# Neighbourhood attention: scaling, maximum and reciprocal of two heads in one VectorE instruction each

**Profiler page.** The page is one execution under the profiler, slowest core; times in us unless marked ns, Lnnn a source line. Parts: engine busy times, 40 slices in busy tenths (PEclk is TensorE's granted clock), DMA queues, the critical chain, the costliest instruction groups (busy, mean ns, idle before and its releaser), DMA issues.

```text
span 2175.3 us, 30937 instructions
## 1 busy us (share of the span) xinstructions
PE 2082.4 (96%) x12848; PEld 1446.7 (67%) x12848; DVE 951.1 (44%) x1918; ACT 554.9 (26%) x1040; POOL 9.3 (0%) x16
## 2 busy tenths in 40 slices
PE   8999999999999999999997999999898999999987
PEld 7876779998877789999985744443333644444333
DVE  6899735552743345566437522222112522222212
ACT  2124224331135133344236311111112311111111
POOL 0000000000000000000000000000000000000000
PEclk9999999999999999999998999999999999999999
DMA  6445664446444664443224899999999899999996
GB/s 278 155 155 232 251 252 155 173 174 271 155 155 159 267 252 159 189 155 145 100 95 161 336 422 426 425 426 427 428 424 427 361 423 424 427 424 429 426 424 255
DMA packets 50078, 621.20 MB, mean 286 GB/s; under 512 B 5552, under 2 KB 5680, under 8 KB 12080
## 3 DMA queue, kind: packets, MB, share of 16 engines
q1 hardware_dynamic: 49824, 619.51, 69.9%
q10 hardware_dynamic: 144, 0.13, 0.0%
HBM read 618.57 MB, written 1.05 MB: 285 GB/s over the span
## 4 chain that ended last, share of the span: by engine, by line
PE 74%; DMA 16%; DVE 7%; ACT 2%; issue 1%; SPq 0%; DVEq 0%; ACTq 0%
PE bank L688 21%; PE bank L1383 12%; DMA ring<-in_experts 9%; PE bank L1406 7%; DMA arena<-in_experts 6%; PE sums L908 3%; PE sums L907 3%; PE sums L906 3%; PE bank L906 3%; PE bank L908 3%; PE bank L907 3%; PE sums L1416 2%; PE bank L1055 2%; PE bank L1057 2%; PE bank L1056 2%; DVE wide L2071 2%
## 5 line engine op out<-in xcount | busy, mean ns | idle before, releaser
L688 PE MATMUL bank<-h,ring 128*128 128x256 f32 x1568 | 344.5, 381 | 0.0
L688 PEld LDWEIGHTS bank<-h,ring 128*128 128x128 f32 x1568 | 296.8, 190 | 46.6 <-issue 6.1
L2303 DVE TENSOR_TENSOR ring_split<-ring,arena_split 128x2048 fp32r<-128x2048 f32 x64 | 144.2, 2289 | 150.2 <-ACT arena_split L1688 150.0
L2776 DVE TENSOR_TENSOR wide<-bank,wide 128x256 f32<-128x256 f32 x64 | 27.2, 425 | 383.4 <-ACT wide L1879 383.4
L2783 DVE SCALAR_TENSOR_TENSOR scratch_split<-bank,small,wide_split 128x512 fp32r<-128x512 f32 x64 | 48.0, 751 | 272.3 <-ACT wide_split L1887 272.3
L1688 ACT ACTIVATE arena_split<-ring 128x2048 fp32r<-128x2048 f32 x64 | 119.3, 1906 | 157.4 <-PE sums L908 144.1
L1383 PE MATMUL bank<-ring,h 128*64 128x512 f32 x640 | 143.5, 595 | 9.8 <-DMA ring<-in_experts 9.8
L906 PE MATMUL bank<-h_split,arena_split 128*128 128x256 f32 x512 | 146.0, 285 | 1.5 <-DVE scratch_split L2325 1.5
L908 PE MATMUL sums<-smax_split,ring_split 128*128 128x256 f32 x512 | 145.2, 284 | 0.0
L907 PE MATMUL sums<-smax_split,arena_split 128*128 128x256 f32 x512 | 145.2, 284 | 0.0
L906 PE MATMUL sums<-smax_split,arena_split 128*128 128x256 f32 x512 | 145.2, 284 | 0.0
(11 more groups left out here) (401 smaller groups left out, 3568.1 us busy)
## 6 DMA issues: line engine op xcount, KB each, us to landing
ring<-in_stream SPq DMA_DIRECT2D x99, 2048.0 KB, 7.7
ring<-in_experts SPq DMA_DIRECT2D x96, 2048.0 KB, 29.0
arena<-in_experts SPq DMA_DIRECT2D x72, 2048.0 KB, 26.8
arena<-in_experts SPq DMA_DIRECT2D x22, 1024.0 KB, 23.8
stat<-in_experts SPq DMA_DIRECT2D x22, 512.0 KB, 24.6
scratch<-in_experts SPq DMA_DIRECT2D x22, 512.0 KB, 26.4
extra<-in_experts SPq DMA_DIRECT2D x2, 2048.0 KB, 20.8
arena<-in_stream SPq DMA_DIRECT2D x1, 2048.0 KB, 29.4
```

Of the source, the lines that this page charges most:

```text
L688: mm = pe.matmul(dst, a, b, start=(first and i == 0), stop=(i == len(terms) - 1))
L2303: dve.tensor_tensor(split["ring"][:, slot, 2048 * part:2048 * part + 2048], v, HI[("up", "down")[part]][:, j % 2, :].bitcast(F32), ALU.sub ...
```

**Starting point.**

| what | value |
|---|---|
| median of 3 runs | 2179.52 us |
| span of the profiled execution | 2175.3 us |
| TensorE, VectorE, ScalarE busy over the span | 2082.4, 951.1, 554.9 us |
| attention stage, 1143 to 1187 us: TensorE, VectorE, ScalarE busy | 31.39, 35.23, 29.59 us of 44.00 |
| the same stretch: granted TensorE clock, bytes moved | 0.84, 120 GB/s |
| 1130 to 1143 us and 1187 to 1200 us: granted clock | 1.00 and 1.00 |
| first attention instruction of VectorE (L2498) | starts at 1143.20 us |
| first matmul of the projection behind the attention (L1055) | starts at 1191.65 us |
| ScalarE's Exp (L1853), two of them one pair apart | start at 1177.53 and 1181.38 us |
| bytes moved from about 1200 us to the end | 420 to 430 GB/s, DMA busy 0.9 or more |

**Computes.**

```python
s_win = jnp.einsum('bhcqd,bhrckd->bhcqrk', q_r, k_blk)      # q is scaled by 64 ** -0.5
s_win = s_win + bias
s_win = jnp.where(col_ok[:, :, None, :], s_win, -jnp.inf)
s_ctx = jnp.einsum('bhcqd,bhld->bhcql', q_r, k_ctx)
p = jax.nn.softmax(jnp.concatenate([s_win, s_ctx], axis=-1), axis=-1)
o = p[..., :n_win] @ v_blk + p[..., n_win:] @ v_ctx
...
y = jnp.concatenate([y_ret, y_na], axis=-1) @ w_out
```

**Change tried.** The four PSUM banks become one tensor, so that two neighbouring banks can be read by one instruction. VectorE handles a pair at a time: one scaling of both grid parts with the bias, one scaling of both context parts, one maximum, one negation, one reciprocal. The masks of the biases of two heads stand together after the maximum of a pair, and the low part of a result (`yn_low`) stands behind the pair and no longer between its units. ScalarE now scales both units of the pair before, and then takes both exponentials.

```diff
+        bank_row = stack.enter_context(nc.psum_tensor("bank", [P, 4, 512], F32))
+        banks = [bank_row[:, i, :] for i in range(4)]
...
+            fills["n"] += fills["n"] % 2
             for pair in range(8 + 3):
...
-                S.wait(act, "inverted", "na", u)
+                S.wait(act, "inverted", "na", u // 2)
...
+                if 1 <= pair < 9:
+                    na_scale(2 * pair - 2)
+                    na_scale(2 * pair - 1)
                 for u in (2 * pair, 2 * pair + 1):
                     if u < 16:
-                        S.wait(act, "row_max", "na", u)
+                        if u % 2 == 0:
+                            S.wait(act, "row_max", "na", pair)
                         ins = act.activation(na_row(u), na_row(u), ACT.Exp, bias=na_stat(u, 0), accum_out=na_stat(u, 2))
                         S.give(ins, "exps", "na", u)
-                    if 1 <= u < 17:
-                        na_scale(u - 1)
...
+            for pair in range(8 + 1):
+                if pair < 8:
+                    us = (2 * pair, 2 * pair + 1)
+                    hd, t = na_unit(us[0])
+                    for u in us:
+                        take(dve, "s", "na", u)
+                        if u >= 6:
+                            S.wait(dve, "filled", "t", "na", u - 6)
...
+                    both = bank_row[:, at // 2 * 2:at // 2 * 2 + 2, :]
+                    s = na_rows(pair)
                     e0 = 2 - 2 * t
+                    dve.scalar_tensor_tensor(out=s[:, :, 0:T], in0=both[:, :, 0:T], scalar=float(HD) ** -0.5,
+                                             in1=W2["nbias"][:, hd:hd + 2, e0 * GRID:(e0 + 4) * GRID], op0=ALU.mult, op1=ALU.add)
+                    ins = dve.tensor_scalar(s[:, :, T:2 * T], both[:, :, T:2 * T], float(HD) ** -0.5, None, ALU.mult)
...
+                    link(dve.tensor_reduce(na_stats(pair, 0), s, AX.X, ALU.max))
+                    S.give(dve.tensor_scalar(na_stats(pair, 0), na_stats(pair, 0), -1.0, None, ALU.mult), "row_max", "na", pair)
+                if pair % 2 == 1 and pair < 7:
+                    mask_bias(pair + 1)
+                    mask_bias(pair + 2)
+                if pair >= 1:
+                    S.wait(dve, "exps", "na", 2 * pair - 1)
+                    S.give(dve.reciprocal(na_stats(pair - 1, 2), na_stats(pair - 1, 2)), "inverted", "na", pair - 1)
+                if pair == 1:
                     ab_low(C_ABOUT, 1, 1)
+                if pair == 2:
                     ab_low(C_ABOUT + 1, 0, 0)
+                if pair in (5, 7):
+                    yn_low((pair - 5) // 2)
```

More of the change, by code:

```diff
@@ L315, in two_blocks_kernel @@
         norm_cols = sb("norm_cols", [P, 3, 4 * KT])
-        banks = [stack.enter_context(nc.psum_tensor(f"bank{i}", [P, 512], F32)) for i in range(4)]
+        bank_row = stack.enter_context(nc.psum_tensor("bank", [P, 4, 512], F32))
+        banks = [bank_row[:, i, :] for i in range(4)]
         sums = [stack.enter_context(nc.psum_tensor(f"sums{i}", [P, 512], F32)) for i in range(4)]
@@ L431, in na_row, with na_rows, na_stats @@
             return smax[:, u % 6, :] if u % 6 < 4 else flat2(scratch[:, at:at + 2, :])
+        def na_rows(pair):
+            first = 2 * pair % 6
+            return (smax[:, first:first + 2, :] if first < 4 else flat2(scratch[:, 4:8, :]).rearrange("p (a b) -> p a b", a=2))
+        def na_stats(pair, n):
+            return small[:, 48:96].rearrange("p (u s) -> p u s", s=8)[:, 2 * pair % 6:2 * pair % 6 + 2, n]
         def na_stat(u, n, count=1):
@@ L2501, in _ @@
             mask_bias(0)
+            mask_bias(1)
             def yn_low(pair):
@@ L2508, in yn_low @@
                 S.give(ins, "yn_low", pair)
[L2510 to L2516, removed]
+            for pair in range(8 + 1):
[6 more added lines that the diff above has]
+                            S.wait(dve, "filled", "t", "na", u - 6)
+                    at = S.of("bank", "s", "na", us[0])[1]
+                    assert at % 2 == 0 or not counted
+                    both = bank_row[:, at // 2 * 2:at // 2 * 2 + 2, :]
+                    s = na_rows(pair)
@@ L2517, in _ @@
                     e0 = 2 - 2 * t
-                    dve.scalar_tensor_tensor(out=s[:, 0:T], in0=bank[:, 0:T], scalar=float(HD) ** -0.5,
-                                             in1=W2["nbias"][:, hd, e0 * GRID:(e0 + 4) * GRID], op0=ALU.mult, op1=ALU.add)
-                    ins = dve.tensor_scalar(s[:, T:2 * T], bank[:, T:2 * T], float(HD) ** -0.5, None, ALU.mult)
+                    dve.scalar_tensor_tensor(out=s[:, :, 0:T], in0=both[:, :, 0:T], scalar=float(HD) ** -0.5,
+                                             in1=W2["nbias"][:, hd:hd + 2, e0 * GRID:(e0 + 4) * GRID], op0=ALU.mult, op1=ALU.add)
@@ L2521, in _ @@
+                    ins = dve.tensor_scalar(s[:, :, T:2 * T], both[:, :, T:2 * T], float(HD) ** -0.5, None, ALU.mult)
                     m = S.give(ins, "dve_read")
-                    read("dve_read", m, "s", "na", u)
+                    for u in us:
+                        read("dve_read", m, "s", "na", u)
                     dve.wait_ge(S.sem("dve_read"), m)
-                    link(dve.tensor_reduce(na_stat(u, 0), s, AX.X, ALU.max))
-                    S.give(dve.tensor_scalar(na_stat(u, 0), na_stat(u, 0), -1.0, None, ALU.mult), "row_max", "na", u)
@@ L2534, in _ @@
+                if pair % 2 == 1 and pair < 7:
[5 more added lines that the diff above has]
+                if pair == 1:
                     ab_low(C_ABOUT, 1, 1)
-                if u == 5:
+                if pair == 2:
                     ab_low(C_ABOUT + 1, 0, 0)
-                if u >= 10 and u % 4 == 2:
-                    yn_low((u - 10) // 4)
+                if pair in (5, 7):
+                    yn_low((pair - 5) // 2)
```

**Predicted.** VectorE was taken as the busiest engine (35.23 of 44 us), with ScalarE the limit in the last three pairs. Gains of 1, 0.6 and 0.4 us sum to 2 us: 2179.5 - 2.0 = 2177.5 us, between 2173.5 and 2181.5 us.

**After the run.** Change in run time: +0.14%.

The kernel became slower: 2183.99 us against 2180.22 us (medians of 21 runs each). The ratio estimated from all these runs is 1.0014, with a 95% interval of 1.0008 to 1.0021.

What follows compares the result with a forecast made beforehand.

Steps and rivals of the forecast that it cites:

- What VectorE saves: VectorE's instructions in the attention stage: some 0.7 us less busy time a pair, taken as 0.5 us, 4 us over eight pairs.
- No gain up to the third pair's weight split: VectorE's third-pair split waits for ScalarE's: expected no earlier than before, so savings up to there are lost.
- 1 us gained behind the split and 0.6 us in the later pairs, with ScalarE as the limit: After the third pair's split: 1 us gained, then 0.6 us in later pairs; ScalarE limits the last three.
- The end of the stage: Last two units: a result's low part leaves the path; the last pair's later first exponential leaves 0.4 us gained.
- The way to the other side: Exponentials wait, TensorE gaps, half clock two pairs longer, 2.5 us each against 0.5 saved: 2184 us; slower by over 0.2%: 0.08.
- From the stage to the end: Expert loads start when the attention stage frees their slots, so they move with it: 2179.5 - 2.0 = 2177.5 us.

**Why the prediction was wrong.**

I forecast 2177.5 us, between 2173.5 and 2181.5 us, and gave 0.74 to a change within 0.2%. The kernel takes 2183.99 us, 3.8 us more than before. That is 0.14% and so within that band, but it lies above the range and on the other side of the kernel before.

**The main cause.** In the new order VectorE computes the masks of two later heads ahead of the reciprocal of the pair before, in three of the eight pairs; before, each mask stood behind the reciprocal. Those masks take 1.15 us at a time and nobody waits for them; the reciprocal is what ScalarE's scalings, TensorE's transposes and, through TensorE's order, the next scores wait for. With only the masks moved behind the reciprocal the kernel took 2177.99 us, 6.0 us less than the change, and the attention stage (first bias mask to first matmul of the projection) 46.2 instead of 50.3 us. By the means of the runs, which spread widely in that kernel, the difference is 4.3 us. With the reciprocal moved further, ahead of the maximum, the kernel took 2176.94 us. With the new order but every merged instruction taken apart again it took 2184.07 us, the same as the change.

**What VectorE saves.** I counted 142 ns beside the columns of an instruction and 0.7 us of busy time a pair. The durations bear that out: 688 + 681 + 1222 + 169 + 164 ns after, twice 418 + 414 + 686 + 154 + 154 ns before, 0.73 us less. Its busy time over 1143 to 1187 us, where overlapping instructions count once, fell by 3.4 us, near the 4 us I took. But with the reciprocal on time, two instructions in place of each merged one took 2177.85 us against 2176.94 us merged, which the intervals do not tell apart. So no more than about 1 us of what VectorE saves shows in the time.

**No gain up to the third pair's weight split.** I expected VectorE's part of this split, which waits for ScalarE's, no earlier than before. It started at 1160.97 instead of 1160.83 us. This step held.

**1 us gained behind the split and 0.6 us in the later pairs, with ScalarE as the limit.** The gain in the later pairs is the step that failed. I took ScalarE to be busy without a break and let its work set the pace. In fact it stood idle for 2.30 us in the sixth pair, waiting for a reciprocal whose inputs had been ready 3.9 us before it ran. The 1 us behind the split was gained: the fifth pair's scores started 1.55 us sooner than before (1164.61 against 1166.16 us). The third pair's transposes, next in TensorE's order, then waited 1.30 us for their scalings and started only 0.17 us sooner (1167.99 against 1168.16 us), but the seventh pair's scores were 1.40 us ahead again (1175.33 against 1176.73 us). The loss came in the turn behind them: the last pair's scores started 0.96 us later than before (1181.55 against 1180.59 us), so that in place of a gain of 0.6 us in the later pairs this turn alone lost 2.36 us. The diff shows maximum and masks ahead of the reciprocal, and the prediction put no price on that. VectorE kept to its order even where a later instruction was ready: the reciprocal, ready at 1173.55 us, stood behind the sixth pair's scalings, maximum and negation and behind 1.15 us of masks. The Trainium skill, "Perfetto Trace Analysis", section "Tensor Engine Instruction (MATMUL, LD_WEIGHTS)", calls VectorE's queue strict FIFO, and this trace agrees.

**The end of the stage.** I expected 0.4 us from taking the low part of a result off the path. Between the last pair's scores and the projection there were 11.06 us before and 12.36 us after, so 1.3 us was lost. Of that 0.92 us passed before VectorE's first scaling of the pair, 2.05 instead of 1.13 us behind the start of the scores: these ran at half clock, 1.80 instead of 1.13 us, and the merged scaling needs both heads' scores. Behind the scaling the end took 10.31 instead of 9.93 us, so the expected gain of 0.4 us was a loss of 0.38 us. There VectorE's last reciprocal waited 2.49 us for the exponentials of both heads, which stood behind two scalings that had themselves waited 1.11 us for the reciprocal before.

**The way to the other side.** I had named exponentials that wait for both heads and for the masks, gaps in TensorE's work, and its clock at half for two pairs longer, ending at 2184 us; slower by over 0.2% had a chance of 0.08. The number is nearly what came, but by luck. The sixth pair's exponentials did not wait for the masks: their maximum was negated at 1176.18 us, ahead of them, and they started at 1178.88 us because they stood behind the late scalings. With the exponentials put ahead of the scalings they started at 1176.41 us, and the kernel stayed at 2184.05 us. What mattered was that the scalings were late. The clock was one part of the loss. With TensorE's 1.95 us wait filled by dummy matmuls, the multiplication by the values and the next scores together took 1.55 us less, and the kernel stayed at 2183.81 us, as the filling delayed the transposes by 1.15 us.

**From the stage to the end.** I let the shift of the stage pass one to one to the expert loads and the end, which was too little. The loads into the ring started 2.25 us later, of which 1.85 us arose in the stage and 0.41 us ahead of it. The copy of the pool's rows, behind the first mixture of experts, came 3.2 us later, and the median is 3.8 us higher. In the same way the kernel with the reciprocal ahead of the maximum is 3.6 us shorter in its stage than the change and 7.05 us shorter in all. Across all eight kernels the medians go with the start of these loads in the profiles: 2176.9 to 2178.0 us where they start at 1201.4 to 1202.8 us, 2180.2 us at 1203.5 us, and 2183.8 to 2184.1 us at 1205.1 to 1207.3 us. Each stage was seen in one execution only, and what adds the rest stays open.

**What to carry to other kernels.**

When instructions of two units are merged, the order around them changes too, and that can cost more than the merging saves. After such a merge, look for results that another engine waits for, however tiny (here a reciprocal of 128x2), and put them ahead of work that nobody waits for yet. Before judging the merge, try the new order with the old instructions (here it cost the same, 2184.07 us), and the merged instructions with the result in its old place behind the maximum, ahead of the masks (2177.99 us). When a trace shows an engine at its limit, check that the rewritten order still feeds it: ScalarE, which I took for the limit, stood idle for 2.30 us in one turn.

**What the runs showed of the hardware.**

- A VectorE instruction that reads two neighbouring PSUM banks paid nothing visible for the second bank: 688 and 681 ns for 128x512 read from two banks, with 418 and 414 ns for 128x256 from one. The second 256 columns cost 267 to 270 ns, and 256 more columns of the maximum cost 268 ns (1222 ns for 1024, 686 ns for 512).
- In the changed kernel TensorE's clock was at half for the work after an idle time of 1.95 us (granted clock of 0.54 from 1179.60 to 1183.20 us), and stayed at full when dummy matmuls filled that time (multiplication by the values of 1.09 us at 1180.54 us, 1.98 us without the filling). The clock was full again for the transposes at 1183.28 us (1.09 us).
- In the kernel with the reciprocal ahead of the maximum the clock also fell, behind an idle time of 1.65 us (transposes of 1.97 us at 1185.02 us). In the kernel with the masks moved it did not fall behind an idle time of 1.57 us at the same point of the work. The length of the idle time alone does not tell which: in the changed kernel itself the work behind an idle time of 1.82 us, at 1187.22 us, ran at full clock (multiplication by the values of 1.09 us). The one fall that was filled cost 1.55 us of TensorE's work, and each profile has to be looked at for its own.
- Among the runs of the changed kernel those with a lower mean granted clock took longer: 2182.0 us on average at 0.995 (5 runs), 2184.2 us at 0.993 (12 runs).
